# Decay bias as a broadcast tile, paired scores and a new order of work in a hybrid mixer ahead of a mixture of experts

## What was changed

The running sum `ncum` of the fox decay is written to DRAM and read back by a broadcast DMA into a tile `cumb` on all 128 partitions; GpSimd adds the causal mask to it, and VectorE adds the tile to the scores, so the second score matmul is gone. `scores` now issues two heads together, whose operands lie in different halves of the partitions. The inverse is put together in one 128x128 tile `TF` per unit (zero block by GpSimd), and `apply` multiplies it in one matmul, for the second chunk with both right-hand sides side by side. Four of the eight late modulation pieces run among the projections instead (`mid_rows`) and their slabs move up in the stream. After the inverse the recurrent outputs come ahead of the fox heads 4 to 7, and the first half of the output projection is interleaved with the last heads. ScalarE's and VectorE's lists follow that order.

```diff
-        stream += [('in', j) for j in (3, 1, 0, 2, 4, 5, 7, 6)]
-        stream += [('ada', 4 + j) for j in range(NROWS)]
+        stream += [('in', 3), ('in', 1), ('ada', 4), ('in', 0), ('ada', 5), ('in', 2), ('ada', 6), ('in', 4), ('ada', 7)]
+        stream += [('in', j) for j in (5, 7, 6)]
+        stream += [('ada', 8 + j) for j in range(4)]
         stream += [('out', j) for j in range(NOUT)]
...
+            pool.wait_ge(S("p_mm"), INT)
+            g.memset(TF[HD:P, :, 0:HD], 0.0).then_inc(S("TF_zero"), 1)
+            pool.wait_ge(S("TF_zero"), 1)
+            pool.wait_ge(S("ncum_ready"), 1)
+            pool.dma_start(cum_d.rearrange("(h t) -> h t", t=T), ncum[:, :]).then_inc(S("cum_out"), 16)
+            pool.wait_ge(S("cum_out"), 16)
+            pool.dma_start(cumb[:, :, :].rearrange("p h t -> p (h t)"), cum_d.partition_broadcast(P)).then_inc(S("cum_in"), 16)
+            pool.wait_ge(S("cum_in"), 16)
+            for part in range(4):
+                hs = slice(2 * part, 2 * part + 2)
+                mask = causal[:, :].unsqueeze(1).to_broadcast([P, 2, P])
+                step(g.tensor_tensor(cumm[:, hs, :], cumb[:, hs, 0:P], mask, ALU.add))
+                g.tensor_tensor(cumb[:, hs, P:T], cumb[:, hs, P:T], mask, ALU.add).then_inc(S("cum_ready"), 1)
+                pool.wait_ge(S("cum_ready"), part + 1)
...
-                tt(p_h[:, 0:P], b[:, 0:P], causal[:, :], ALU.add)
-                tt(p_h[:, 2 * P:3 * P], b[:, 2 * P:3 * P], causal[:, :], ALU.add)
-                v.tensor_copy(p_h[:, P:2 * P], b[:, P:2 * P]).then_inc(S("s_ev"), 1)
+                dve.wait_ge(S("cum_ready"), h // 2 + 1)
+                tt(p_h[:, 0:P], b[:, 0:P], cumm[:, h, :], ALU.add)
+                tt(p_h[:, P:3 * P], b[:, P:3 * P], cumb[:, h, :], ALU.add).then_inc(S("s_ev"), 1)
...
+            def mid_rows(j):
+
+                ada_rows(4 + j, j, j == 0, j == 3)
+
             for n in range(5):
                 project(n)
+            mid_rows(0)
...
-            def scores(h):
-
-                m, rows = tile_of(h)
-                if h >= 2:
-                    pe.wait_ge(S("s_ev"), h - 1)
-                else:
-                    pe.wait_ge(S("ncum_ready"), 1)
+            def scores(pair):
+
+                pe.wait_ge(S("s_ev"), 2 * pair)
                 for t in range(TT):
                     n = (t + 1) * P
-                    o = bank[h % 2][:, t * P:t * P + n]
-                    mm(o, pf[rows, m, t * P:(t + 1) * P], pf[rows, 4 + m, 0:n], start=True, stop=False)
-                    i = mm(o, ident[0:NH, h:h + 1].to_broadcast([NH, P]), ncum[:, 0:n], start=False, stop=True)
-                i.then_inc(S("s_mm"), 1)
+                    for h in (2 * pair, 2 * pair + 1):
+                        m, rows = tile_of(h)
+                        i = mm(bank[h % 2][:, t * P:t * P + n], pf[rows, m, t * P:(t + 1) * P], pf[rows, 4 + m, 0:n],
+                               start=True, stop=True)
+                        if t == TT - 1:
+                            i.then_inc(S("s_mm"), 1)
...
+            def apply(u):
+
+                cc, h = u // NH, u % NH
+                if cc == 0:
+                    i = mm(bank[4][:, h * HD:(h + 1) * HD], TF[:, u, :], MV0[:, h * HD:(h + 1) * HD], start=True, stop=True)
+                else:
+                    i = mm(bank[6 + h // 4][:, (h % 4) * P:(h % 4 + 1) * P], TF[:, u, :],
+                           MVA[:, h, :, :].rearrange("p a v -> p (a v)"), start=True, stop=True)
...
             scores(0)
-            late_rows((0,))
             for h in range(1, 5):
                 level_t(6 + h)
                 level_x(7 + h)
-                late_rows((2 * h - 1, 2 * h) if h < 4 else (7,))
-                scores(h)
+                late_rows((3 + h,))
+                if h % 2 == 0:
+                    scores(h // 2)
                 turn_probs(h - 1)
                 if h >= 2:
                     attend(h - 2)
...
-            scores(7)
-            attend(5)
-            turn_probs(6)
             pe.wait_ge(S("QT_ready"), 1)
...
-            attend(6)
-            turn_probs(7)
+            pe.wait_ge(S("mrows_ready"), 1)
+            attend(4)
+            turn_probs(5)
+            scores(3)
...
             pe.wait_ge(S("mixr_ready"), 1)
-            for n in range(4):
-                if n == 2:
-                    pe.wait_ge(S("mixf_ready"), 1)
-                mix_out(n, 0)
+            mix_out(0, 0)
+            turn_probs(7)
+            attend(7)
+            mix_out(1, 0)
+            pe.wait_ge(S("osq"), 2)
+            head_sums(osq, 5)
+            pe.wait_ge(S("og_ready"), 2)
+            mix_out(2, 0)
+            pe.wait_ge(S("inv_ready"), 4)
+            back_heads(oinv, 0, (1, 5), 17)
+            mix_out(3, 0)
+            pe.wait_ge(S("mixf_ready"), 1)
             for n in range(4):
                 mix_out(n, 1).then_inc(S("wo_mm"), 1)
```

More of the change, by code:

```diff
@@ L184, in build @@
         Vt = at_slot(4, "Vt", [P, TT, NC])
-        A0t = at_slot(5, "A0t", [P, NC])
+        MV0 = at_slot(5, "MV0", [P, NC])
+        MVA = at_slot(10, "MVA", [P, NH, 2, HD])
         Kbt = at_slot(5, "Kbt", [P, NC], off=2048)
         qsq = at_slot(8, "qsq", [P, NF, T])
-        TdU = at_slot(8, "TdU", [P, NU, BLK])
+        TF = at_slot(22, "TF", [P, NU, P])
+        cumb = at_slot(6, "cumb", [P, NH, T])
+        cumm = at_slot(9, "cumm", [P, NH, P])
         ksq = at_slot(9, "ksq", [P, NF, T])
@@ L204, in build @@
         blk = tail("blk", [P, P])
-        lrmask = tail("lrmask", [P, 2, P], I32)
+        lrmask = tail("lrmask", [P, 2, P], I8)
         levd = tail("levd", [P, len(LEVELS) - 1, BLK], I8)
@@ L215, in build @@
         ncum = tail("ncum", [NH, T])
-        csw = tail("csw", [P, KT, 2 * CAP - 1])
+        csw = tail("csw", [P, KT, CAP + NROWS - 1])
         sumsel = tail("sumsel", [P, NROWS])
@@ L221, in build @@
         modc = tail("modc", [P, 16])
-        ss = tail("ss", [P, 2])
-        rs = tail("rs", [P, 2])
+        ssrs = tail("ssrs", [P, 4])
+        ss, rs = ssrs[:, 0:2], ssrs[:, 2:4]
         bfc = tail("bfc", [NH, 1])
@@ L228, in build @@
         rinv = tail("rinv", [P, 2, 2])
-        TMV = at_slot(0, "TMV", [P, TT, NC])
-        TA = at_slot(2, "TA", [P, NC], off=2048)
-        MV = at_slot(1, "MV", [P, TT, NC])
+        mid4 = tail("mid4", [P, NC])
+        TMA = at_slot(0, "TMA", [P, NH, 2, HD])
+        TMV0 = at_slot(2, "TMV0", [P, NC], off=2048)
         QT = at_slot(2, "QT", [P, NF, P])
@@ L505, in _ @@
                 g.tensor_copy(t[:, :, :], identd[:, :].unsqueeze(1).to_broadcast([P, NU, BLK])).then_inc(S("T_ident"), 1)
+            pool.wait_ge(S("p_mm"), INT)
[12 more added lines that the diff above has]
+                pool.wait_ge(S("cum_ready"), part + 1)
             pool.wait_ge(S("y_mm"), 3)
-            pool.wait_ge(S("mod_out"), 16)
             pool.dma_start(x1[:, :, :], x[0].rearrange("(t p) n -> p t n", p=P)).then_inc(S("late_in"), 16)
-            for n, t in enumerate((gate1, shift2, scale2)):
-                pool.dma_start(t[:, :], mod_d[n * D:(n + 1) * D].partition_broadcast(P))\
-                    .then_inc(S("late_in"), 16)
+            pool.wait_ge(S("s_ev"), NH)
             pool.dma_start(n2g[:, :], norm2_g[0].partition_broadcast(P)).then_inc(S("late_in"), 16)
             pool.dma_start(wr[:, :, :], wview(w_router[0])).then_inc(S("late2_in"), 16)
+            pool.wait_ge(S("mod_out"), 16)
+            for n, t in enumerate((gate1, scale2, shift2)):
+                row = (0, 2, 1)[n]
+                pool.dma_start(t[:, :], mod_d[row * D:(row + 1) * D].partition_broadcast(P))\
+                    .then_inc(S("late_in"), 16)
             for q in range(CT):
@@ L655, in _ @@
                 take_tile(n)
+            act_e.wait_ge(S("ada_used"), 8)
+            a.activation(mid4[:, :], bank[4][:, :], ACT.Copy).then_inc(S("quarters_ready"), 1)
             act_e.wait_ge(S("tm_src"), 3)
@@ L676, in _ @@
                 act_e.wait_ge(S("mv_mm"), cc + 1)
-                a.activation(MV[:, cc, :], bank[2 + cc][:, :], ACT.Copy).then_inc(S("mv_ev"), 1)
+                dst = MVA[:, :, 0, :] if cc else MV0[:, :].rearrange("p (h v) -> p h v", h=NH)
+                a.activation(dst, bank[2 + cc][:, :].rearrange("p (h v) -> p h v", h=NH), ACT.Copy).then_inc(S("mv_ev"), 1)
             take_tile(23)
@@ L718, in _ @@
             for h in range(4):
+                soften(h)
                 take_x(8 + h)
-                soften(h)
                 if h:
@@ L726, in _ @@
             take_prT(3)
-            for n, (dst, b) in enumerate(((TMV[:, 0, :], 4), (TMV[:, 1, :], 6), (TA[:, :], 7))):
+            for n, (dst, b) in enumerate(((TMV0[:, :], 4), (TMA[:, 0:4, :, :].rearrange("p h a v -> p (h a v)"), 6),
+                                          (TMA[:, 4:8, :, :].rearrange("p h a v -> p (h a v)"), 7))):
                 act_e.wait_ge(S("tx_mm"), n + 1)
```

(81 more changed lines are left out.)

19 lines of the change are left out of this document (10 added, 9 removed).

## The computation

```python
mod = silu(c) @ w_ada + b_ada                 # shift1, scale1, gate1, shift2, scale2, gate2
p = modulate(rms_norm(x), shift1, scale1) @ w_in
y_rwkv = rwkv7_mix(p[..., :RWKV_COLS], ...)   # state = state * decay + sa kk a + v k, token by token
# fox_mix: blocks of 128 queries
s = einsum('bhqd,bhkd->bhqk', qb, kb) * scale
s = s + cum[:, :, q0:kv_len, None] - cum[:, :, None, :kv_len]   # cum: running sum of log_sigmoid
s = where(mask, s, -inf); pr = softmax(s); o = rms_norm(pr @ v) * sigmoid(og)
x = x + gate1 * (concat([y_rwkv, y_fox]) @ w_out)
h = modulate(rms_norm(x), shift2, scale2)
x = x + gate2 * moe_ffn(h)                    # 32 experts, top 4: gate_up, swiglu, down
return rms_norm(x, final_g)
```

## The kernel as it stood

| | before |
|---|---|
| median of 3 runs | 1331.23 us (1324.29 to 1331.44) |
| the profiled execution's own time | 1329.89 us |
| its span in the trace | 1328.2 us |
| mean granted clock of TensorE | 0.905 |
| TensorE busy | 1098.5 us (83%) |
| VectorE / ScalarE / GpSimd busy | 293.1 / 213.6 / 94.7 us |
| moved by DMA | 458.17 MB, mean 345 GB/s |

### Its profile

The page is one execution under the profiler, slowest core; times in us unless marked ns, Lnnn a source line. Parts: engine busy times, 40 slices in busy tenths (PEclk is TensorE's granted clock), DMA queues, the critical chain, the costliest instruction groups (busy, mean ns, idle before and its releaser), DMA issues.

```text
span 1328.2 us, 28926 instructions
## 1 busy us (share of the span) xinstructions
PE 1098.5 (83%) x11215; PEld 535.3 (40%) x11216; DVE 293.1 (22%) x808; ACT 213.6 (16%) x487; POOL 94.7 (7%) x197
## 2 busy tenths in 40 slices
PE   4989999989798666666998999987669699969995
PEld 1768885654444111111344444442113244424442
DVE  0245434243321000000122111121001012101222
ACT  1331123230211000000111111110001011101212
POOL 8000000010000000000000000000000000000000
PEclk9889999779699877777999999998778899989997
DMA  9532219744999999999999979999999999999484
GB/s 351 204 111 73 104 66 334 301 168 138 415 420 421 422 422 422 422 422 422 422 422 422 422 287 423 410 424 421 422 421 422 422 422 422 422 421 421 205 342 163
DMA packets 81264, 458.17 MB, mean 345 GB/s; under 512 B 6950, under 2 KB 8064, under 8 KB 32048
## 3 DMA queue, kind: packets, MB, share of 16 engines
q1 hardware_dynamic: 74816, 419.49, 77.4%
q10 hardware_dynamic: 4976, 33.10, 6.0%
q0 software_dynamic: 1440, 5.13, 1.1%
HBM read 455.58 MB, written 2.11 MB: 345 GB/s over the span
## 4 chain that ended last, share of the span: by engine, by line
PE 52%; SPq 18%; DMA 15%; DVE 9%; issue 3%; ACT 2%; ACTq 1%; DVEq 0%
PE bank L1814 18%; SPq L357 14%; DMA raw<-in_w_gate_up 11%; PE bank L1827 9%; PE bank L1394 8%; SPq L361 3%; PE bank L1787 3%; PE bank L1723 2%; DMA odd<-in_w_gate_up 2%; PE bank L1836 2%; DMA raw<-in_w_ada 2%; DVE ups L1309 1%; PE bank L1359 1%; DVE aT L1314 1%; DVE gated L1296 1%
## 5 line engine op out<-in xcount | busy, mean ns | idle before, releaser
L1814 PE MATMUL bank<-raw,xT 128*32 128x512 f32 x1600 | 218.4, 678 | 84.4 <-DMA raw<-in_w_gate_up 68.4
L1814 PE MATMUL bank<-odd,xT 128*32 128x512 f32 x1664 | 205.3, 633 | 42.2 <-DMA odd<-in_w_gate_up 42.2
L1296 DVE TENSOR_TENSOR gated<-bank,bias_i 128x256 f32<-128x256 f32 x51 | 21.7, 425 | 707.4 <-PE bank L1836 707.4
L1814 PEld LDWEIGHTS bank<-raw,xT 128*32 128x32 f32 x1600 | 50.1, 115 | 234.6 <-DMA raw<-in_w_gate_up 136.4
L1827 PE MATMUL bank<-raw,aT 128*32 128x256 f32 x2016 | 118.9, 380 | 20.4 <-DVE aT L1314 20.1
L1814 PEld LDWEIGHTS bank<-odd,xT 128*32 128x32 f32 x1664 | 54.8, 112 | 175.9 <-issue 93.0
L541 POOL TENSOR_TENSOR gatehot<-onehot,gates 128x128 f32<-128x128 f32 x102 | 54.9, 557 | 905.4 <-PE bank L1803 883.3
L1394 PE MATMUL bank<-hT,raw 128*128 128x256 f32 (+1 forms) x496 | 115.0, 391 | 1.7 <-ACT hT L594 1.7
L797 ACT ACTIVATE evg<-bank 128x512 f32<-128x512 f32 x51 | 30.4, 597 | 528.9 <-PE bank L1814 528.9
L1394 PEld LDWEIGHTS bank<-hT,raw 128*128 128x128 f32 (+1 forms) x496 | 94.2, 192 | 20.0 <-issue 5.2
L1827 PE MATMUL bank<-dn,aT 128*32 128x256 f32 x1248 | 73.2, 381 | 22.6 <-DVE aT L1314 21.0
(11 more groups left out here) (385 smaller groups left out, 887.5 us busy)
## 6 DMA issues: line engine op xcount, KB each, us to landing
raw<-in_w_gate_up SPq DMA_DIRECT2D x128, 1024.0 KB, 28.4
odd<-in_w_gate_up SPq DMA_DIRECT2D x128, 1024.0 KB, 26.5
raw<-in_w_down SPq DMA_DIRECT2D x49, 1024.0 KB, 27.3
dn<-in_w_down SPq DMA_DIRECT2D x48, 1024.0 KB, 28.1
raw<-in_w_down ACTq DMA_DIRECT2D x31, 1024.0 KB, 9.1
raw<-in_w_ada SPq DMA_DIRECT2D x12, 2048.0 KB, 10.5
raw<-in_w_in SPq DMA_DIRECT2D x7, 2048.0 KB, 8.1
raw<-in_w_out SPq DMA_DIRECT2D x2, 2048.0 KB, 13.0
```

Of the source, the lines that this page charges most:

```text
L1296: body.step("gate", tt(gated[:, :, :, :], turned[:, :, 0:2, :], bias_i[:, :, 0:2].unsqueeze(3).to_broadcast([P, 4, 2, CAP]), ALU.add))
L1814: g = mm(bank[0][j * CAP:(j + 1) * CAP, :], xT[:, u % 2, u // 2, :], gu_slab(u, p)[:, j * NC:(j + 1) * NC], start=u == 0, stop=u == KT - 1)
```

## Forecast, written ahead of the run

TensorE was taken to set the pace at about 60 to 330 us, with the experts' DMA-bound weight stream behind it. Savings of 32 us less charges of 8.3 and 10 us gave net 14 us: 1316 us, range 1302 to 1331.

## On the chip

New time over old: 0.991, so faster.

| | before | after |
|---|---|---|
| median | 1329.08 us (1321.59 to 1331.44, 8 runs) | 1313.49 us (1311.58 to 1317.27, 8 runs) |
| ratio, 95% interval | | 0.991 (0.9881 to 0.9939) |
| the profiled execution's own time / span | 1329.89 / 1328.2 us | 1313.23 / 1311.3 us |
| mean granted clock | 0.905 | 0.908 |
| TensorE busy | 1098.5 us | 1078.2 us |

The kernel became about 0.9% faster: 12 us by the ratio, 15.6 us between the two medians.

The account below looks back on a forecast made before the run.

Parts of the forecast that it names:

- 32 us of work taken off TensorE's path: Ahead of the experts: bias matmuls 11.1 us, paired wide scores 3.3, late modulation pieces and their wait 10.9, filled idle 6.9.
- 18 us of charges against it: Four modulation pieces reappearing ahead of 200 us, 8.3 us, and new waits in the last heads' softmax, 10 us.
- the bias matmuls and half of the wide scores, 14.4 us, go: Fox heads' scores on TensorE: rank-8 bias matmuls removed, 11.1 us; pairing heads may halve the wide scores, 3.3 us more.
- The rival, slower if the bias tile comes late: Bias broadcast behind a write, VectorE holding inverse updates behind it: 20 us stall on top of charges, 1337 us; slower 0.12.
- 10 us of new waits come in the last heads' softmax: Last heads' softmax, now later in a chain VectorE - ScalarE - TensorE: 10 us of new waits charged, without a row.
- the new order fills 6.9 us of idle in the norm tail: TensorE at 280 to 300 us: fox heads' tail and the output projection's first half can fill 6.9 us of idle.
- the early modulation pieces cost 8.3 us against 10.9 us saved: Four of eight late pieces leave, with a 2.6 us wait, saving 10.9 us; 8.3 us reappear ahead of 200 us.
- what is saved ahead of the experts appears at the end almost one for one: The experts' weight stream, DMA engines 0.95 busy for 928 us, follows the output projection, so earlier savings should reach the end.

## Review

### Why the prediction came out near, by steps of which several failed

The prediction named 1316 us, from 32 us of work taken off TensorE's path and 18 us of charges against it. The kernel took 1313.49 us. Direction and size held; the steps behind them held only in part, and that the sum came near is in good part luck.

**The main cause is the inverse used as whole 128x128 tiles, and the prediction's sum did not hold it at all.** The kernel before with this part alone (and a few small things of the changed kernel, such as the recurrent outputs scaled in one fused VectorE operation) took 1316.25 us against 1326.55, a ratio of 0.9925 (0.9902 to 0.9949). The changed kernel with the inverse applied as 64x64 blocks again took 1321.08 us against 1313.49; as ratios to the kernel before, 0.9954 (0.9936 to 0.9973) against 0.991 (0.9881 to 0.9939), which is 6 us with intervals that just meet. Undone one at a time, the other parts cost nothing that can be measured: the old order of work 1312.72 us, the bias as matmuls 1313.67 us, the modulation pieces late 1314.54 us. The pairing of the heads was not undone alone.

**It does not act by its shorter products alone.** At the full clock the 72 block products take 5.6 us (251.1 to 256.7 us in an execution of before) and the 16 whole ones 3.9 us (249.4 to 253.3 in the changed kernel), 1.7 us less. The rest seems bound up with TensorE's granted clock. In one execution of before (1329.89 us) the engine ran the block products, the clock fell to 0.50, the lower of its two levels, and stood there some 27 us while the trace shows the engine busy: the stretch from the products to the output projection, 40.4 us in the other profiled execution (1321.74 us, clock at 1.00 behind the products), took 52.8 us. With the blocks put into the changed kernel, one execution had about 10 us at that level behind the products and took 1322.56 us, another had none and took 1315.48 us. In the seven profiles of kernels with whole products the clock fell there four times, for 3 to 4 us each. The time of the products does not explain it: the kernel before with the whole inverse alone and every whole product issued twice, 7.7 us in place of 3.9, took 1321.34 us, and was still faster than before (ratio 0.9963, 0.9945 to 0.9981). Its way to the experts is not shorter: take from the experts' start, for each microsecond of TensorE's busy time, one minus the granted clock, as an estimate of what the low clock cost, and 321.7 us are left, against 318.9 and 320.5 in the two profiles of before.

The Trainium skill, "TensorE: Matmul & The Clock Gate", Part 1, has the engine's clock at one of two rates, half and full. The traces agree: outside the moments of change the granted clock reads 1.00 or 0.50, and the 128x512 matmuls that sum the modulation rows took some 592 ns at 1.00 and 1042 ns in the stretch at 0.50.

By this estimate some 4 us of the gain are work (319.7 us, the mean of before's two profiles, less 315.6), about half of it the whole inverse's. That the other 8 to 12 us are less time lost to the low clock is an inference from single profiles and is not shown at the medians: the two profiles of before lost 31.4 and 20.8 us to it, the changed kernel's 17.7. Why one execution of a kernel meets a long low clock in busy time and the next does not is open, and so is what it is in the block form that keeps the clock down. The association is shown, by 26.7 and 10.1 us at the low level in two of four profiles with blocks against 4 us at most in seven with whole products; the mechanism is not.

**That the bias matmuls and half of the wide scores, 14.4 us, go.** They went, the wide scores even from 6.6 to 2.4 us, and nothing came of it, because their place was taken by a wait of 10.3 us for the first heads' probabilities. With the bias put back as matmuls the kernel took 1313.67 us. The Trainium skill, "TensorEngine Tiling (Array Packing)", Key Properties, says that tiles of the array work independently of each other; the trace agrees, the score matmuls of two heads in different halves of the partitions overlapped: the 16 wide ones, 377 ns each in the mean and so 6.0 us end to end, occupied TensorE for 2.4 us.

**The rival, slower if the bias tile comes late, with 16.1 us to land and a stall of 20 us.** The stall came true, at half its price and for another reason. The 1 MB broadcast landed in 5.3 us. The tile was late because GpSimd's list put a clearing of another tile, which waits for the last projection, ahead of it: the sum was ready at 195.1 us and its way out began at 209.9 us. With the clearing moved behind the tile, the wait fell from 10.3 to 1.3 us and the kernel took 1305.10 us, 8.4 us less. This is where the gain expected of the bias tile went.

**That 10 us of new waits come in the last heads' softmax.** The size was met by chance and the place was wrong: 10.3 us at the first heads, behind the tile, and 0.6 us later.

**That the new order fills 6.9 us of idle in the norm tail.** This step failed. From the start of the inverse's products to the end of the output projection TensorE idles 6.9 us in the kernel before and 6.5 us in the changed one; the idle only moved to earlier times with the work. With the old order put back alone it is 5.3 us, and the kernel took 1312.72 us. Under the new order the output projection begins 4.5 us earlier and is stretched by 3.5 us, as the last fox heads now run inside it. Two misses of like size and opposite sign, these 6.9 us that were counted and not won and the inverse that was won and not counted, brought the sum close to the measured time.

**That the early modulation pieces cost 8.3 us against 10.9 us saved.** This held as far as it can be measured: put back late they give 1314.54 us, a difference within the spread.

**That what is saved ahead of the experts appears at the end almost one for one.** This held: from the experts' first token products to the end it is 976.7 to 979.6 us in all eleven profiles of these kernels.

### What to carry to other kernels

Price every part of a change, also the one that looks like tidying: here the largest gain came from the part that the sum left out. When work is handed to another engine, read that engine's own list for what stands ahead of the hand-over; a clearing of 1 us that waited for another engine cost 8.4 us. Follow idle time with the work it belongs to: a window at fixed times looked filled here only because the work had moved out of it. And where two profiles of one kernel differ by several microseconds, separate busy time at the lower clock from work before explaining a difference of single profiles.

### What the runs showed that was not expected

- Two executions of the unchanged kernel, 1329.89 and 1321.74 us, differ by how long TensorE was busy at the lower clock ahead of the experts: an estimated 31.4 against 20.8 us.
- In one execution of the kernel before the granted clock stood at 0.50 for some 27 us (249.6 to 276.3) in which the trace shows TensorE busy without a gap, with 64x64 products, matmuls of 8 rows and 8 columns, and single heads' scores. In the other execution the same instructions ran at 1.00.
- A broadcast of 1 MB from DRAM to all partitions landed in 5.3 us in the changed kernel and in 6.2 us when sent earlier, where half a megabyte on the same queue had taken 16.1 us in the kernel before, issued together with two more of its size. The 8 KB write ahead of the broadcast took 6.2 us in the changed kernel and 1.9 us when sent earlier.
